# Moving one activation-block sum and its rounding remainder from VectorE to GpSimd in the squared-ReLU MLP of a streaming encoder layer

**Profile.** One profiled execution on the slowest core, in us unless ns is written; L12 is line 12 of the kernel. 1 busy time (PEld: TensorE's weight loads), 2 busy tenths in 40 slices (PEclk: granted clock), 3 DMA queues, 4 the chain that ended last, 5 costly groups with the idle time before them and its releaser, 6 DMA issues.

```text
span 1720.4 us, 25473 instructions
## 1 busy us (share of the span) xinstructions
PE 1688.0 (98%) x10401; PEld 1583.7 (92%) x10401; DVE 1058.0 (61%) x1433; ACT 631.1 (37%) x1118; POOL 362.3 (21%) x409
## 2 busy tenths in 40 slices
PE   6999999999999999999999999999999999999998
PEld 6999989998999999999998888999898889999986
DVE  5566536765511223332262478888888888777786
ACT  5222224544211111111142345555555445454444
POOL 1000023344365555556500110000003000000001
PEclk9999999999999999999999999999999999999999
DMA  6111102001766666666543135655653554545543
GB/s 198 26 39 48 55 38 54 2 4 29 226 200 203 199 218 185 207 198 196 184 141 116 50 98 174 190 187 183 189 190 111 160 170 149 159 158 161 180 151 122
DMA packets 203502, 238.70 MB, mean 139 GB/s; under 512 B 9050, under 2 KB 165415, under 8 KB 203388
## 3 DMA queue, kind: packets, MB, share of 16 engines
q1 hardware_dynamic: 194748, 205.62, 39.4%
q0 software_dynamic: 8640, 31.46, 4.7%
HBM read 195.96 MB, written 41.10 MB: 138 GB/s over the span
## 4 chain that ended last, share of the span: by engine, by line
PE 76%; DVE 7%; issue 1%; ACT 1%; POOL 0%; POOLq 0%; DVEq 0%; ACTq 0%
PE ps L1975 26%; PE ps L2887 18%; PE ps L2916 14%; PE ps L2830 6%; PE ps L2899 3%; PE ps L1383 2%; PE ps L1406 1%; DVE w_lo L2528 1%; DVE rows L2634 1%; PE ps L1465 0%; PE ps L1480 0%; PE ps L1322 0%; PE ps L1489 0%; DVE xn_hi L2600 0%; DVE ft L1138 0%
## 5 line engine op out<-in xcount | busy, mean ns | idle before, releaser
L2528 DVE TENSOR_TENSOR w_lo<-ff_raw,w_hi 128x1024 fp32r<-128x1024 f32 x222 | 272.6, 1234 | 72.5 <-ACT w_hi L2292 72.5
L2292 ACT CAST w_hi<-ff_raw 128x1024 fp32r<-128x1024 f32 x222 | 230.5, 1050 | 175.6 <-PE ps L2916 122.5
L1975 PE MATMUL ps<-xn_hi,g_hi 128*128 128x384 f32 x672 | 224.9, 335 | 0.0
L1975 PE MATMUL ps<-xn_lo,g_hi 128*128 128x384 f32 x672 | 224.5, 334 | 0.0
L1975 PE MATMUL ps<-xn_hi,g_lo 128*128 128x384 f32 x672 | 224.5, 334 | 0.0
L2887 PE MATMUL ps<-x_half,w_hi 128*128 128x320 f32 (+1 forms) x832 | 194.0, 303 | 0.5 <-ACT hid L2329 0.5
L1740 DVE TENSOR_TENSOR g_lo<-g_raw,g_hi 128x1024 fp32r<-128x1024 f32 x36 | 47.7, 1324 | 175.0 <-ACT g_hi L1730 175.0
L2887 PE MATMUL ps<-x_half,w_lo 128*128 128x320 f32 (+1 forms) x512 | 154.9, 302 | 0.0
L2887 PEld LDWEIGHTS ps<-x_half,w_hi 128*128 128x128 f32 x832 | 142.2, 189 | 1.7 <-issue 0.9
L2634 DVE TENSOR_TENSOR rows<-ps,rows 128x512 f32<-128x512 f32 x196 | 125.7, 682 | 6.3 <-PE ps L2916 5.1
L1975 PEld LDWEIGHTS ps<-xn_hi,g_hi 128*128 128x128 f32 x672 | 126.1, 188 | 0.3 <-issue 0.2
(11 more groups left out here) (343 smaller groups left out, 3692.7 us busy)
## 6 DMA issues: line engine op xcount, KB each, us to landing
ff_raw<-ff_sums SPq DMA_DIRECT2D x116, 512.0 KB, 3.8
ff_sums<-ff_prep POOLq DMA_DIRECT2D x60, 512.0 KB, 4.3
ff_raw<-in_w_down SPq DMA_DIRECT2D x58, 512.0 KB, 4.2
ff_raw<-in_w_up SPq DMA_DIRECT2D x48, 512.0 KB, 3.8
ff_prep<-in_w_up SPq DMA_DIRECT2D x32, 512.0 KB, 4.6
g_raw<-in_w_in SPq DMA_DIRECT2D x28, 512.0 KB, 5.9
ff_prep<-in_w_down SPq DMA_DIRECT2D x56, 256.0 KB, 3.4
w_raw<-in_w_in SPq DMA_DIRECT2D x16, 512.0 KB, 3.9
```

Of the source, the lines that this page charges most:

```text
L1975: last = nc.tensor.matmul(ps[:, ORDER[n % 8], 0:NW], a[:, u % 3, w], x[:, c, rows_of(g)], start=(c == 0 and m == 0), stop=(c == ks - 1 and ...
L2292: nc.scalar.copy(hi[slot(t, j)][:, :], raw_of(t, j)).then_inc(hi_done, 1)
L2528: nc.vector.tensor_tensor(lo[s][:, :], raw_of(t, j), hi[s][:, :].bitcast(F32), ALU.subtract).then_inc(lo_done, 1)
```

**Old kernel.**

- time, median of 3: 1722.44 us (1722.07 to 1725.25)
- profiled execution: 1722.31 us, span 1720.4 us
- TensorE (PE) busy: 1688.0 us, 98%
- VectorE (DVE) busy: 1058.0 us, 61%
- ScalarE (ACT) busy: 631.1 us, 37%
- GpSimd (POOL) busy: 362.3 us, 21%
- VectorE busy, 1000 to 1300 us (turns of the first group): 80 to 89 of 100 us
- GpSimd busy, 1000 to 1300 us: 0
- TensorE's waits from 640 us on: for the rest of a block, hid_lo (L2600): 2.0 us in 6 times; for ScalarE (L2329): 0.7 us in 3
- the fourth sum on VectorE (L2617): 13 times, median 687 ns
- its rest on VectorE (s_lo of L2600): 13 times, median 681 ns

**Reference program.**

```
h = x + mixed @ w_o
f = jnp.square(jax.nn.relu(rmsnorm(h, norm2_g) @ w_up)) @ w_down
y = rmsnorm(h + f, final_g)
```

**Modification.** In the squeezed turns the fourth sum s4 = a12 - s2 and the rest of s4 are made by GpSimd. Its instructions wait on the same semaphores, and VectorE's rest of s2 now waits until the fourth sum has been made. The sums GpSimd makes for the second group keep their place between turns 7 and 8.

```diff
@@ gpsimd @@
+            def last_sum(t):
+
+                a12, s2, s4 = [form(group(t), name)[2] for name in ("a12", "s2", "s4")]
+                pool.wait_ge(form_sum, H + sums_made(t) + 3)
+                pool.wait_ge(kept_squared, H + squeezed_before(t) + 1)
+                nc.gpsimd.tensor_tensor(s4, a12, s2, ALU.subtract).then_inc(form_sum, 1)
+
+            def rest_of_last(t):
+                hi_, lo_, val = form(group(t), "s4")
+                pool.wait_ge(a_hi_done, rounds(t) + ROUNDED[group(t)].index("s4") + 1)
+                pool.wait_ge(a_lo_done, rounds(t) + RESTED[group(t)].index("s4"))
+                nc.gpsimd.tensor_tensor(lo_, val, hi_.bitcast(F32), ALU.subtract).then_inc(a_lo_done, 1)
...
-            for n in range(3, 7):
-                row_sum(1, n)
+            for t in range(TURNS):
+                if squeezed(t):
+                    last_sum(t)
+                    rest_of_last(t)
+                if t == NFC - 1:
+                    for n in range(3, 7):
+                        row_sum(1, n)
@@ vector @@
             def rest_form(t, name):
                 hi_, lo_, val = form(group(t), name)
                 dve.wait_ge(a_hi_done, rounds(t) + ROUNDED[group(t)].index(name) + 1)
+                if name == "s2":
+                    dve.wait_ge(form_sum, H + sums_made(t) + 4)
                 nc.vector.tensor_tensor(lo_, val, hi_.bitcast(F32), ALU.subtract).then_inc(a_lo_done, 1)
...
-                if n == 4:
-                    dve.wait_ge(form_sum, H + sums_made(t) + 2)
-                    dve.wait_ge(kept_squared, H + squeezed_before(t) + 1)
-                    ins = tensor(s4, a12, s2, ALU.subtract)
                 ins.then_inc(form_sum, 1)
...
                     rest_form(t, "s1")
                     rest_form(t, "a22")
-                    hidden_sum(t, 4)
                     rest(t, UD + 2)
...
                     rest_form(t, "s3")
-                    rest_form(t, "s4")
                     rest(t, UD + 5)
```

More of the change, by code:

```diff
@@ L2604, in hidden_sum @@
                 tensor, g = nc.vector.tensor_tensor, group(t)
-                a11, a12, a21, a22, s1, s2, s4 = [form(g, name)[2] for name in ("a11", "a12", "a21", "a22", "s1", "s2", "s4")]
+                a11, a21, a22, s1, s2 = [form(g, name)[2] for name in ("a11", "a21", "a22", "s1", "s2")]
                 if n == 1:
```

**Forecast.** TensorE was taken to set the pace. About 0.4 us regained in each of six first-group squeezed turns, 2.4 us at most and taken as 2.0 us, gave 1720.4 us, range 1718.2 to 1723.6.

**Effect.** New time over old: 1.0025, so close to no change.

| | before | after |
|---|---|---|
| median of 11 runs each | 1722.62 us | 1728.15 us |
| ratio, 95% interval | | 1.0025 [1.0017, 1.0033] |
| profiled execution (span) | 1722.31 us (1720.4) | 1725.31 us (1723.5) |
| TensorE waits for hid_lo | 2.0 us in 6 | 3.6 us in 7 |
| VectorE, rest of the weights, 222 times | 272.6 us | 279.1 us |

The change makes the kernel slower by 0.25%, which is 1722.62 x 0.0025 = 4.3 us (2.9 to 5.7). The runs of both kernels fall into two groups about 3 us apart, with a mean granted clock mostly of 0.998 or 0.997; in either group the change is 3.0 to 3.3 us above the kernel before, and the medians lie further apart, 5.5 us, because the higher group held 7 of 11 runs after and 4 of 11 before.

The account below looks back on a forecast made before the run.

Parts of the forecast that it names:

- where VectorE sets the pace: TensorE waits for VectorE only in the first group's squeezed turns, six times 0.33 us; the fourth sum (0.68 us) lies in that chain.
- 0.4 us foreseen: In each first-group squeezed turn, about 0.4 us of the 0.68 us taken from VectorE reaches TensorE, six times.
- little or no wait: First group: GpSimd's sum ends between 1055.1 and 1055.7, VectorE wants the rest of s2 at 1055.7, so it hardly waits.
- slower alternative: GpSimd and VectorE hinder each other, the sum takes about 3 us, 0.9 us later six times: 1728 us; chance of slower 0.10.
- upper bound of 1.65 us: Longest time expected for GpSimd's 512-column subtraction, taken as half of the 1024-column one; the lower figure was 1.04 us.
- the slack: GpSimd's second instruction, the rest of s4, has over 1 us to spare in the first group and more in the second.

**Why the prediction was wrong.**

The prediction was 1720.4 us (1718.2 to 1723.6), with 0.10 for slower; the kernel takes 1728.15 us, 0.25% more than before.

**Main cause.** The sum that GpSimd makes and the VectorE instruction that follows in program order, the rest of a weight unit, both read two operands from SBUF, and one is kept out while the other works. GpSimd's sum begins 0.38 us before that instruction and holds it until it is done: 2.32 us in place of 1.22 us. In each of the six squeezed turns of the first group VectorE's chain up to the products' additions loses this 1.10 us and saves 0.60 us, the sum that moved away (0.68 us, less the 0.08 us by which neighbouring instructions overlap). The balance, 1.10 - 0.60 = 0.50 us, is what TensorE loses in each of them (0.49 to 0.53 us, by the length of the half turn with the second multiplication). In the first turn of the second group VectorE's instruction begins first, by 0.03 us, and keeps its length, but the next one, a rest of 256 columns, is held up in its place (1.52 us, 0.42 us before); TensorE loses 0.47 us there. Together that is 3.5 us, inside the 2.9 to 5.7 us of the timing. With a subtraction on GpSimd on a tile of its own at the same moment, added to the kernel before, and VectorE's work and order as they were, VectorE's own sum grew from 0.69 to 1.29 us and the kernel became 0.19% slower; so no wait for GpSimd is needed for the loss.

**Right: where VectorE sets the pace.** The prediction said that TensorE waits for VectorE only in the squeezed turns of the first group, and that the fourth sum lies in that chain. With the sum taken off VectorE and nothing given to GpSimd (the subtraction was left out, and ScalarE copied a12 in its place) the kernel was 0.18% faster, and each of those half turns 0.42 to 0.46 us shorter, for 0.4 us foreseen. One turn was missed: the first of the second group is as tight; it was 0.32 us shorter in that run and 0.47 us longer with the change.

**Wrong: the step "little or no wait".** The prediction compared when GpSimd ends (1055.1 to 1055.7) with when VectorE wants the rest of s2 (1055.7), as though the two engines could work side by side until then. GpSimd did end at 1055.59, as foreseen, and VectorE did not wait for its semaphore. But VectorE wasn't ready at 1055.7: its instruction in between had been held up while GpSimd worked, and the rest of s2 began at 1056.60. The step looked for a wait and overlooked a longer instruction. It had seen the case in its slower alternative ("hinder each other"), put there as a sum of 3 us, and given it one chance in ten; the part that grows on the path is VectorE's, not GpSimd's, and the sum measured 1.61 us. That this alternative gave 1728 us and the median is 1728.15 us is luck: it took 0.9 us from each of six turns, and the runs show about 0.5 us in each of seven.

The trace of the kernel before shows the same thing, outside the squeezed turns, where GpSimd makes the second group's sums:

```profile
1308.66 2.95 POOL L2477 TENSOR_TENSOR x_turned<-x_turned 128x1280 f32<-128x1280 f32 x1
1311.57 3.93 POOL L2479 TENSOR_TENSOR x_half<-x_turned 128x1280 f32<-128x1280 f32 x1
```

```profile
1309.59 0.69 DVE L2624 TENSOR_TENSOR rows<-ps,rows 128x512 f32<-128x512 f32 x1 [2.14 <-PE ps L2899]
1310.20 2.49 DVE L2528 TENSOR_TENSOR w_lo<-ff_raw,w_hi 128x1024 fp32r<-128x1024 f32 x1
1312.62 0.68 DVE L2624 TENSOR_TENSOR rows<-ps,rows 128x512 f32<-128x512 f32 x1
1313.22 3.37 DVE L2528 TENSOR_TENSOR w_lo<-ff_raw,w_hi 128x1024 fp32r<-128x1024 f32 x1
```

The two rests of the weights, otherwise 1.22 us, take 2.49 and 3.37 us and end 1.08 and 1.09 us after the GpSimd instruction that was at work when they began (1311.61 and 1315.50), while the additions from PSUM beside GpSimd keep their 0.68 to 0.69 us. So the step could have been priced before the change was made. The 3.28 us of the 1024-column subtraction, from which the prediction took its upper bound of 1.65 us, is such a case too: the three others like it take 2.4 us, and it began 1.01 us before a VectorE instruction on two operands in SBUF ended. That the bound came near the measured 1.61 us is in part luck, since here too GpSimd was first kept out, until VectorE's rest ended at 1054.44.

**Right: the rest of s4 costs nothing.** With this instruction alone on GpSimd the kernel took 0.9996 of the time before [0.9987, 1.0005]. It isn't only the slack, as the prediction had it. VectorE is first there and then adds products from PSUM, which GpSimd doesn't hold up (three additions in 1.88 us beside it).

**Where the sum would have cost nothing.** Put beside VectorE's additions from PSUM, the sum on GpSimd took 1.30 us and lengthened nothing; the kernel took 0.9995 of the time before [0.9986, 1.0004], against 1.0025 for the change. The halves of the six turns and of the first of the second group, which the change made 3.5 us longer, were 0.8 us shorter than before; VectorE's wait of 0.38 us for the sum used up most of the rest. What such a placement could bring with more room for the sum was not tried.

**What to carry to other kernels.**

Before moving an elementwise operation with two SBUF operands from VectorE to GpSimd, look at which VectorE instruction runs at that moment: beside one with two operands in SBUF the work isn't parallel, and GpSimd, slower for the same columns (1.04 to 1.30 us against 0.69 us), cost VectorE more than it took off; beside additions that read PSUM it cost nothing that could be measured here. In a profile this shows as longer instructions and not as idle time or a wait, so compare the mean length of the neighbours, and price a transfer by the length of the GpSimd instruction that is put in VectorE's way. Instructions of the kernel at hand that already run beside GpSimd can show this before anything is changed. A cheap test is a GpSimd instruction on a tile of its own, at the planned moment, with nothing waiting for it.

**What the runs showed of the hardware.**

- Who began first decided who was held up. With GpSimd first, a VectorE instruction of 1.22 us took 2.32 us; with VectorE 0.23 us ahead, it kept 1.22 us and GpSimd's 512 columns took 2.16 us.
- In the second group the sum starts behind the weight rest (0.03 us in the first turn, 0.20 us in the turn shown), is kept out (2.16 us in the turn shown), and then holds the next VectorE instruction, a rest of 256 columns, for 1.1 us (1.52 us; 0.42 us before). After the first turn of the group TensorE doesn't notice, since VectorE has room there:

```profile
1443.92 1.22 DVE L2546 TENSOR_TENSOR w_lo<-ff_raw,w_hi 128x1024 fp32r<-128x1024 f32 x1
1445.05 1.52 DVE L2620 TENSOR_TENSOR hid_lo<-hid,hid_hi 128x256 fp32r<-128x256 f32 x1
```

```profile
1444.12 2.16 POOL L2490 TENSOR_TENSOR s_sum<-hid,x_turned 128x512 f32<-128x512 f32 x1 [36.49 <-ACT hid L2327]
```
